# Fused two-block kernel: GpSimd roots ahead of its weight subtracts, residual updates of token tiles 2 and 3 later by steps, their squares split, in front of the second block

## The edit

- GpSimd: the root for pair 0 of `d0` is placed after step 6 of the last part of `w2`, so ahead of the subtract that belongs to step 7, in place of behind it. The root for the residual of pair 1 is placed ahead of the layer's first step, in place of after the first step with its subtract.
- VectorE: in `residual_pair(1)`, the gain of the second tile leaves the stretch ahead of the norming and becomes the first part of the woven stream; the two pairs of updates follow at steps 2 and 3, in place of 1 and 2.
- ScalarE: the squares of tiles 2 and 3 are placed one at step 4 and one at step 5 of the `sm` product, in place of both at step 5 (with `prep_pair("d0", 1)`).

No operation is added or removed.

```diff
@@ -1484,6 +1484,15 @@
                 high(ks[k + 1])
             yield 0
 
+    def squares_d0(ts):
+        for t in ts:
+            A.wait_ge(dve, ("x", "ml1", t))
+            if t:
+                A.wait_ge(act, ("ss", "d0", t - 1))
+            a.activation(c.TM["ml1"][:, :], c.X[:, t, :], ACT.Square, accum_out=c.st[:, t:t + 1]).then_inc(
+                act.h, act.up(("ss", "d0", t)))
+            yield
+
     def prep_pair(n, j):
         cols = slice(256 * j, 256 * j + 256)
 
@@ -1495,13 +1504,8 @@
         ts, scratch = (2 * j, 2 * j + 1), "two" if n == "d1" else "ml1"
         if n == "d1":
             run(half_squares(1, ts))
-        else:
-            for t in ts:
-                A.wait_ge(dve, ("x", "ml1", t))
-                if t:
-                    A.wait_ge(act, ("ss", n, t - 1))
-                a.activation(c.TM[scratch][:, :], c.X[:, t, :], ACT.Square, accum_out=c.st[:, t:t + 1]).then_inc(
-                    act.h, act.up(("ss", n, t)))
+        elif j == 0:
+            run(squares_d0(ts))
         yield 0
         yield 0
         A.wait_ge(product, ("rb", n, j))
@@ -2008,8 +2012,10 @@
             a.activation(c.SM[:, b, :], c.bank((sm_stage(i, b), b))[:, 0:332], ACT.Copy).then_inc(act.h, act.up(("sm", i, b)))
 
         second = prep_pair(f"d{i}", 1)
-        yield from beside(weave(product_gemm(("sm", i, 0), 4, 8, sm, (0, 1)), first, 1.0), only(second, 3),
-                          ((5, 6, 8), (3, 4, 8))[i])
+        lead = weave(product_gemm(("sm", i, 0), 4, 8, sm, (0, 1)), first, 1.0)
+        if i == 0:
+            lead = beside(lead, squares_d0((2, 3)), (4, 5))
+        yield from beside(lead, only(second, 3), ((5, 6, 8), (3, 4, 8))[i])
         onward(second, 2)
         yield from weave(product_gemm(("sm", i, 1), 4, 8, sm, (2, 3)), second, 1.0)
         decays(i)
@@ -2231,6 +2237,8 @@
         v.tensor_tensor(r, ss[:, :, 0], ss[:, :, 1], ALU.add).then_inc(dve.h, dve.up(("rsum", "ml1", j)))
         V.wait_ge(dve, ("rsum", "ml1", j))
         v.tensor_scalar(r, r, 1.0 / 1024, 1e-6, ALU.mult, ALU.add).then_inc(dve.h, dve.up(("rmean", "ml1", j)))
+        if j:
+            yield
         gain(ts[1])
         yield
         V.wait_ge(pool, ("rr", "ml1", j))
@@ -2982,7 +2990,7 @@
         second = prep_pair(f"d{i}", 1)
         main = beside(weave(product_gemm(("sm", i, 0), 4, 8, lambda b: None, (0, 1)), first, 1.0), only(second, 3),
                       ((6, 7, 7), (5, 6, 7))[i])
-        yield from beside(main, stream, (1, 2)) if i == 0 else main
+        yield from beside(main, stream, (1, 2, 3)) if i == 0 else main
         onward(second, 2)
         yield from weave(product_gemm(("sm", i, 1), 4, 8, lambda b: None, (2, 3)), second, 1.0)
         yield from delta_in(i)
@@ -3275,7 +3283,7 @@
             last = (n, gr) == ("ml1", 3)
             for h in range(3 if last else 2):
                 out = product_gemm(("w2", n, gr, h), nt, 8, lambda b: None, tokens(h) if last else None)
-                yield from beside(beside(out, residual_pair(0), (1, 4)), only(ahead, 5), (7, 7, 8, 8, 8)) if h == 2 else out
+                yield from beside(beside(out, residual_pair(0), (1, 4)), only(ahead, 5), (6, 7, 8, 8, 8)) if h == 2 else out
 
         for gr in range(4):
             for h in range(2):
@@ -3464,7 +3472,7 @@
     first = prep_pair("d0", 0)
     run(weave(mlp("ml1", first, 0.0), steps, 0.5))
     ahead = [prep_pair("d1", 0)]
-    run(layer(0, first, residual_pair(1)))
+    run(layer(0, first, onward(residual_pair(1), 1)))
     run(layer(1, ahead[0]))
 
 
```

## What the kernel has to compute

```python
def rmsnorm(u, g):
    uf = u.astype(jnp.float32)
    y = uf * lax.rsqrt(jnp.mean(uf * uf, axis=-1, keepdims=True) + EPS)
    return (y * g.astype(jnp.float32)).astype(u.dtype)

def first_block(...):
    ...
        h2 = modulate(rmsnorm(xl_new, g_pre_mlp[i]), ml[3], ml[4])
        xl_new = xl_new + ml[5] * rmsnorm(sqrelu_mlp(h2, w_mlp_in[i], w_mlp_out[i]), g_post_mlp[i])
    ...

def hybrid_layer(x, norm_g, w_in, ...):
    h = rms_norm(x, norm_g)
    proj = jnp.einsum('btd,de->bte', h, w_in)
    (qa, ka, va, za, ba, aa, ub, zb, qc, kc, vc, zc, iq, ik, iw, gates) = split_columns(proj)
    ...
    return x + jnp.einsum('btd,de->bte', merged, w_out).astype(x.dtype)
```

## Baseline

| what | value |
|---|---|
| time, median of 3 runs | 2931.16 us (2930.39 to 2932.27) |
| profiled execution | 2930.19 us, span 2928.9 us |
| PE busy over the span | 2837.6 us, 97% |
| DVE, ACT, POOL busy over the span | 1376.2, 1144.4, 1320.5 us |
| mean granted clock of TensorE | 0.992 |
| PE busy in 1655 to 1660 us | 4.94 of 5 us, clock 1.00 |
| PE busy in 1660 to 1664 us | 2.94 of 4 us, clock 1.00 |
| PE busy in 1664 to 1668 us | 1.18 of 4 us, clock 0.83 |
| PE busy in 1673 to 1677 us | 3.96 of 4 us, clock 0.51 |
| PE busy in 1682 to 1686 us | 2.47 of 4 us, clock 1.00 |

### Profiler output for the unedited kernel

The page is one execution under the profiler, slowest core; times in us unless marked ns, Lnnn a source line. Parts: engine busy times, 40 slices in busy tenths (PEclk is TensorE's granted clock), DMA queues, the critical chain, the costliest instruction groups (busy, mean ns, idle before and its releaser), DMA issues.

```text
span 2928.9 us, 41107 instructions
## 1 busy us (share of the span) xinstructions
PE 2837.6 (97%) x16278; PEld 2341.6 (80%) x16278; DVE 1376.2 (47%) x2568; ACT 1144.4 (39%) x1955; POOL 1320.5 (45%) x851
## 2 busy tenths in 40 slices
PE   7789999999999999989999999999999999999999
PEld 6577778888888786778888787888878878888887
DVE  4448643241211476632121466776543468667432
ACT  4353554553332443543332444232433544323332
POOL 4253247874444442244444553344534633435344
PEclk9999999999999999999999999999999999999999
DMA  6834014553223323032223332111222421112223
GB/s 251 321 105 155 34 50 152 180 160 100 94 94 129 111 81 148 1 108 94 94 94 101 103 110 74 58 58 58 86 72 87 133 92 48 66 58 73 87 72 115
DMA packets 84862, 300.69 MB, mean 103 GB/s; under 512 B 9536, under 2 KB 9920, under 8 KB 84288
## 3 DMA queue, kind: packets, MB, share of 16 engines
q1 hardware_dynamic: 84672, 298.07, 30.8%
HBM read 295.94 MB, written 2.10 MB: 102 GB/s over the span
## 4 chain that ended last, share of the span: by engine, by line
PE 84%; DVE 10%; ACT 2%; issue 2%; POOL 1%; DMA 1%; SPq 0%; POOLq 0%; ACTq 0%; DVEq 0%
PE ps L639 65%; PE ps L612 5%; DVE ps L2430 4%; PE ps L814 3%; PE ps L835 2%; PE ps L667 1%; PE ps L1011 1%; PE ps L1074 1%; PE ps L1085 1%; PE ps L939 1%; POOL t L3079 1%; PE ps L1252 1%; DVE t L2730 1%; DVE t L2768 1%; PE ps L952 0%
## 5 line engine op out<-in xcount | busy, mean ns | idle before, releaser
L639 PE MATMUL ps<-t,t 128*128 128x512 f32 (+3 forms) x9936 | 2217.6, 381 | 23.6 <-DVE t L2134 7.6
L639 PEld LDWEIGHTS ps<-t,t 128*128 128x128 f32 x9936 | 1780.1, 189 | 370.6 <-issue 35.8
L3079 POOL TENSOR_TENSOR t<-t,t 128x1024 fp32r<-128x1024 f32 (+3 forms) x464 | 1082.6, 2338 | 1082.6 <-ACT t L1397 1047.6
L1397 ACT ACTIVATE t<-t 128x1024 fp32r<-128x1024 f32 (+3 forms) x464 | 476.7, 1030 | 840.6 <-PE ps L639 789.4
L612 PE MATMUL ps<-t,t 128*128 128x128 f32 (+2 forms) x1662 | 238.7, 278 | 25.5 <-DVE t L2339 3.8
L612 PEld LDWEIGHTS ps<-t,t 128*128 128x128 f32 (+2 forms) x1662 | 190.2, 141 | 72.6 <-ACT t L1542 16.6
L2533 DVE TENSOR_TENSOR ps<-ps,t 128x512 f32<-128x512 f32 (+1 forms) x96 | 57.2, 605 | 344.7 <-ACT t L1735 344.7
L2550 DVE TENSOR_TENSOR t<-ps,t 128x512 f32<-128x512 f32 x56 | 38.2, 691 | 201.1 <-PE ps L639 201.0
L2430 DVE SCALAR_TENSOR_TENSOR ps<-t,t,ps 128x512 f32<-128x512 f32 (+1 forms) x174 | 116.1, 667 | 6.4 <-ACT ps L1650 0.6
L3099 POOL TENSOR_TENSOR t<-t,t 128x4 f32<-128x4 f32 (+2 forms) x96 | 86.4, 900 | 60.0 <-DVE t L2138 27.3
L814 PE MATMUL ps<-t,t 96*128 96x384 f32 (+1 forms) x320 | 104.6, 449 | 4.8 <-DVE t L2293 2.4
(11 more groups left out here) (279 smaller groups left out, 2483.2 us busy)
## 6 DMA issues: line engine op xcount, KB each, us to landing
t<-in_wbig SPq DMA_DIRECT2D x424, 512.0 KB, 3.5
t<-in_wmod SPq DMA_DIRECT2D x96, 512.0 KB, 6.6
t<-in_wbig SPq DMA_DIRECT2D x16, 416.0 KB, 3.2
t<-in_wbig SPq DMA_DIRECT2D x16, 332.0 KB, 2.9
t<-in_wbig SPq DMA_DIRECT2D x14, 256.0 KB, 2.6
t<-in_wbig SPq DMA_DIRECT2D x6, 384.0 KB, 3.1
t<-in_x SPq DMA_DIRECT2D x1, 2048.0 KB, 7.8
out<-t SPq DMA_DIRECT2D x8, 256.0 KB, 4.4
```

What stands on the lines that cost most here:

```text
L639: m = p.matmul(out, lhs, rhs, start=kk == 0 and n == 0, stop=kk == tiles - 1 and n == 2)
L1397: a.activation(c.hi(w), c.raw(w), ACT.Copy).then_inc(w_hi.h, w_hi.up(("cut", w)))
L3079: g.tensor_tensor(c.lo(w), c.raw(w), c.hi(w).bitcast(F32), ALU.subtract).then_inc(w_lo.h, w_lo.up(("cut", w)))
```

## Timing with the edit

The kernel needs nearly the same time, 0.16% less.

The changed kernel takes 2924.6 us, median of 17 runs (2921.23 to 2928.08), beside 2928.7 us of the kernel before, median of 17 runs (2925.59 to 2932.27). The ratio is 0.9984, with a 95% interval of 0.9978 to 0.9990: faster by 0.16%, clear of the noise. The difference of the medians is 4.1 us, the ratio is worth 4.7 us.

A forecast was written before the change was run, and what follows sets the result against it. TensorE, busy 97% of the span, was taken as the bound, so only its holes and slow clock could give time: 2.5 us plus 1 us, about 3.5 us, so 2927.7 us, between 2924.4 and 2930.8.

The forecast's parts named there:

- likeliest case: Whole kernel: about 3.5 us faster, to 2927.7 us; within 0.2% given 0.82, faster by over 0.2% given 0.15.
- the price of VectorE's wait for the second root: Second residual pair: VectorE's wait of 2.21 us falls away, reaching TensorE as a 0.5 us hole before the third step.
- The step on the first root: End of first block: mean and root 1.1 us earlier, gain moved 0.3 us, so TensorE's first sm step about 1.4 us earlier.
- The step on the clock: About four slow steps: clock staying up, 4 chances in 10, lets about 2.5 us through; as a mean, 1 us.
- The step on the squares: Ahead of pair 0's last step: squares moved ahead and split remove 0.6 us of TensorE's 0.74 us hole.
- The way to a slower kernel: Pair 1: later updates hold it back until the clock falls, four steps at 0.83 us more, 2934.5 us; slower given 0.03.

The follow-up runs named there:

- the run that was to hold the clock up in that kernel: Kernel after with 11 extra matmuls (1, 4 and 6) in TensorE's holes; stage 25.10 us, time ratio 0.9985 (0.9976 to 0.9994).

## Looking back

### Why the gain was there, and larger than its parts were sized

The main cause: in front of the second block VectorE's list with its waits, not TensorE, sets the time, and the change took the waits for GpSimd's roots out of it. The stage from the last matmuls of the first block's MLP to TensorE's unbroken run fell from 28.25 to 23.29 us. Moving only the two roots ahead of GpSimd's subtracts brought 3.89 of these 4.96 us, and moving only the second one 2.10 us. Up to 0.9 of the 3.89 us can have come by way of the clock, which was back earlier with the roots moved.

- **The prediction's likeliest case was a gain of 3.5 us, which it held to be within 0.2%, with an earlier root, a shorter wait and perhaps a faster clock.** The kernel became faster by 0.16% (0.10 to 0.22%), clear of the noise, 4.1 us by the medians and 4.96 us in the stage. The direction of the sum was right and its total low; the price of one wait and the price of the clock were wrong. The time that it named, 2927.7 us, was reckoned from 2931.16 us, a median of three runs; over 17 runs the kernel before takes 2928.7 us.
- **The step that failed most is the price of VectorE's wait for the second root.** The prediction saw the wait, 2.21 us, but priced it at the hole that it left on TensorE ahead of the third step, 0.5 us. TensorE was running slow then and its steps hid the wait; the wait itself delayed every later low part. With this one root moved, the stage lost 2.10 us, while TensorE's hole ahead of the first step and its slow start stayed as they were. These 1.6 us are about all that the sum of 3.5 us lacks of the 4.96; the misses in the other terms nearly cancel.
- **The step on the first root was right in its sum, not in its parts.** It said that the mean on VectorE is held up by GpSimd's subtracts and that TensorE's first step would start about 1.4 us earlier, 1.1 by the root and 0.3 by the gain that leaves VectorE's list ahead of the norming. The mean fell from 1.31 to 0.17 us, and the first step starts 4.97 us after the last MLP matmuls begin in place of 6.66: 1.7 us earlier. With the roots alone moved, norming and first step started only 0.76 us earlier; with the updates and squares alone moved, the gain with them, 0.6 us. The low size of the one part made up for the high size of the other.
- **The step on the clock failed too.** The prediction called it the other half, worth up to 2.5 us, and with 4 chances in 10 that the clock stays up 1 us as a mean. In the trace after, the clock fell all the same, and two steps run slow in place of four, so on TensorE the clock does look like half of the gain. With TensorE kept busy by extra matmuls through all eight steps of the kernel before, its clock stayed at 1.00 and the stage fell by only 0.79 us. With extra matmuls only ahead of the first step, the first two steps ran at full clock, but what they gave back turned into a hole ahead of the third, where TensorE waits 2.58 us for VectorE, and the stage stayed at 28.24 us. The 0.79 us come from one place: VectorE waits 0.94 us for the transposes of pair 0's last tile, which TensorE issues behind a slow step, and it needn't at full clock. That the mean of 1 us lies near 0.79 is luck: it is a share of the 2.5 us, for a clock that stays up.
- **The step on the squares had about the right size, read on the wrong engine.** The hole of 0.74 us that TensorE has ahead of the last step of pair 0 was to shrink by 0.6 us; a hole of 0.43 us is left one step earlier, 0.3 us less. But VectorE's waits for ScalarE over the last two tiles of pair 0, where the squares stand ahead of the last high parts, fell from 2.14 to 1.57 us, 0.57 less. These 1.57 us are the largest waits that are left in this list. Splitting the squares and moving the gain and the updates, with the roots left where they were, shortened the stage by 1.50 us, of which 0.6 us is the earlier start of the norming.
- **The way to a slower kernel didn't come about.** Pair 1 was to be held back until the clock fell there. The waits of TensorE around the start of pair 1, 0.47 and 1.06 us, are the same in both traces, at clock 1.00.

What stays open: how the last 1.07 us between the roots alone (24.36 us) and the whole change (23.29 us) divide between the gain, the updates and the squares; they were not run apart, and the 0.57 us of the squares are read from two traces. What the clock is worth once the roots are moved isn't shown either: in the trace after, VectorE waits for TensorE nowhere in pair 0, but the run that was to hold the clock up in that kernel let it fall later. Each stage is read from one execution, and the timed runs confirm the whole change and the two roots, but can't resolve the parts of 1 to 2 us.

### What to carry to other kernels

A wait on an engine that feeds TensorE can be worth more than the hole that it leaves on TensorE: here slow steps hid it, 0.55 us of 2.21, and it came back at the last hand-over of the stage, where 2.10 us were won by its removal. Find the instruction that the end of the stage follows at a fixed distance (here the last low part of pair 0, 8.9 us ahead of the unbroken run in seven kernels of eight), and add up the waits in its engine's list. A short result that another engine waits for goes ahead of long work in the same list when the long work isn't needed yet: here a root of 0.70 us stood behind a subtract of 1.6 us.

### What was unexpected of the hardware

VectorE's residual updates that read x and y, both in SBUF, take 1.41 us a pair where no subtract of GpSimd runs beside them. In two runs, where a subtract began ahead of the pair or 0.1 us behind its start, the pair took 2.14 and 2.76 us, and in the latter the subtract took 2.10 us in place of 1.6. Where it began during the second update of the pair, as in the kernel before and in the kernel after, the updates kept 1.41 us and the subtract took 1.97 and 2.03 us. The updates that read y from PSUM kept 1.41 us beside a subtract. The Trainium skill, in "SBUF — State Buffer", section "Who interferes with whom", says that a VectorE instruction with two inputs in SBUF contends with a GpSimd instruction that reads SBUF, and one with at most one such input outside the two-port modes does not; the traces agree, by these numbers. It also counts `tensor_scalar` among those that can take the shared ports, with which the mean of two columns agrees: 0.17 us alone, 1.31 us behind a subtract.

TensorE's clock went to half in the kernel before while no hole was longer than 1.64 us: it was busy 1.18 of 4 us from 1664 to 1668 us, and the clock was 0.50 from 1667 to 1676 us. It was back at 1.00 from 1677 us on, after four steps at the low clock with a hole of 0.55 us among them.
